# A two-layer transformer with a scan branch: each round's projection ahead of the round's states on TensorE

### What is the reference?

```python
proj = jnp.concatenate([h_ctx, h_lat], axis=1) @ w_in
u, qa, ka, va, qn, kn, vn, gates = jnp.split(proj, splits, axis=-1)
ssm_ctx, ssm_lat = s5_bidirectional(cpart(u), lpart(u), ...)   # linear recurrence, both directions
gqa_lat = gqa_latent(qa, ka, va ...); na_lat = neighborhood_attention(qn, kn, vn ...)
y_lat = gated_merge([glu(ssm_lat, w_glu), gqa_lat, na_lat], lpart(gates), w_branch, w_out)
x = x + g1 * y_lat
x = x + g2 * moe_ffn(modulate(rmsnorm(x, norm2_g), sh2, sc2), ...)
```

### What was edited?

On TensorE, the projection of a round moves from behind that round's `st` to ahead of it; in round 8 the four projections that stood behind the loop move ahead of the last `st`. The order of jobs in `tile_jobs`, which gives the bank of each, is changed in the same way. ScalarE, VectorE and GpSimd keep their order.

```diff
@@ tile_jobs
         for q in range(NQ + 1):
             names += [(l, "wt", q, 0), (l, "wt", q, 1)] if q < NQ else []
+            names += fill[1 + q:2 + q] if q < NQ - 1 else fill[NQ:IN_LOOP] if q == NQ else []
             names += [(l, "st", q - 1)] if q else []
-            names += fill[1 + q:2 + q] if q < NQ - 1 else []
-        names += fill[NQ:IN_LOOP]
@@ TensorE
                             full(job, ins)
+                    for job in fill[1 + q:2 + q] if q < NQ - 1 else fill[NQ:IN_LOOP] if q == NQ else []:
+                        projection(job, c0)
                     if q:
                         o = q - 1
                         job = (l, "st", o)
@@
                         full(job, ins)
-                    if q < NQ - 1:
-                        projection(fill[1 + q], c0)
-                for job in fill[NQ:IN_LOOP]:
-                    projection(job, c0)
```

### What does the profiler show before the change?

The page is one execution under the profiler, slowest core; times in us unless marked ns, Lnnn a source line. Parts: engine busy times, 40 slices in busy tenths (PEclk is TensorE's granted clock), DMA queues, the critical chain, the costliest instruction groups (busy, mean ns, idle before and its releaser), DMA issues.

```text
span 1784.4 us, 39455 instructions
## 1 busy us (share of the span) xinstructions
PE 1662.3 (93%) x15972; PEld 1059.0 (59%) x15972; DVE 787.0 (44%) x1901; ACT 464.5 (26%) x1025; POOL 302.4 (17%) x296
## 2 busy tenths in 40 slices
PE   5999998889999999999999988999798999899996
PEld 2467555554444444477777756676556888655653
DVE  3578864660110111544444468688656111423222
ACT  4011212552000000344444450111035000333332
POOL 0004341880000000201111120044347000000000
PEclk9999998999999999999999998998679999999997
DMA  9410459509211153389999864115580346799995
GB/s 390 132 68 24 136 224 342 102 1 359 112 71 71 71 213 117 157 288 389 391 384 392 326 265 119 47 53 198 193 195 25 129 171 258 275 396 416 406 405 232
DMA packets 106729, 381.20 MB, mean 214 GB/s; under 512 B 40784, under 2 KB 60496, under 8 KB 68752
## 3 DMA queue, kind: packets, MB, share of 16 engines
q1 hardware_dynamic: 86832, 335.45, 50.4%
q0 software_dynamic: 5648, 33.16, 5.4%
q10 hardware_dynamic: 14128, 10.85, 2.3%
HBM read 360.55 MB, written 29.36 MB: 219 GB/s over the span
## 4 chain that ended last, share of the span: by engine, by line
PE 74%; DVE 8%; DMA 6%; POOL 4%; issue 3%; ACT 2%; SPq 2%; ACTq 0%; DVEq 0%; POOLq 0%
PE tile_ps L708 61%; PE out_ps L708 6%; PE turn_ps L708 5%; POOL arena L2257 3%; SPq L596 2%; DMA h<-in_wpack 2%; DMA vn<-in_wpack 2%; PE turn_ps L1039 1%; DVE arena L2076 1%; DMA x<-in_xT 1%; DMA ring<-in_wpack 1%; DVE arena L2168 1%; DVE smx L2058 1%; ACT arena L1526 1%; PE tile_ps L933 0%
## 5 line engine op out<-in xcount | busy, mean ns | idle before, releaser
L708 PE MATMUL tile_ps<-h,ring 128*128 128x512 f32 (+1 forms) x1312 | 478.2, 520 | 4.1 <-ACT h L1292 3.8
L708 PEld LDWEIGHTS tile_ps<-h,ring 128*128 128x128 f32 x1312 | 254.8, 195 | 211.0 <-issue 193.5
L708 PE MATMUL tile_ps<-arena,ring 128*128 128x512 f32 (+1 forms) x704 | 235.3, 486 | 2.4 <-issue 2.4
L708 PEld LDWEIGHTS tile_ps<-arena,ring 128*128 128x128 f32 x704 | 133.6, 190 | 95.3 <-issue 86.3
L708 PE MATMUL tile_ps<-arena 128*32 128x256 f32 (+2 forms) x2896 | 164.4, 336 | 9.3 <-DMA arena<-u_scratch 4.0
L2257 POOL TENSOR_SCALAR arena<-arena,smx 128x512 f32<-128x512 f32 (+1 forms) x96 | 129.1, 1363 | 71.2 <-DVE smx L2064 70.7
L708 PEld LDWEIGHTS tile_ps<-arena 128*32 128x32 f32 (+1 forms) x2896 | 112.8, 119 | 45.4 <-issue 10.6
L1498 ACT ACTIVATE arena<-tile_ps 128x512 f32<-128x512 f32 (+1 forms) x56 | 27.5, 491 | 347.3 <-PE tile_ps L708 347.3
L2098 DVE TENSOR_TENSOR arena<-tile_ps,arena 128x512 f32<-128x512 f32 (+1 forms) x32 | 17.9, 558 | 212.2 <-PE tile_ps L708 212.2
L708 PE MATMUL out_ps<-arena 64*128 64x64 f32 (+2 forms) x1032 | 95.9, 350 | 11.0 <-issue 10.7
L708 PEld LDWEIGHTS out_ps<-arena 64*128 64x128 f32 (+2 forms) x1032 | 76.9, 216 | 18.8 <-issue 18.1
(11 more groups left out here) (367 smaller groups left out, 2293.4 us busy)
## 6 DMA issues: line engine op xcount, KB each, us to landing
ring<-in_wpack SPq DMA_DIRECT2D x176, 1024.0 KB, 8.6
arena<-in_wpack SPq DMA_DIRECT2D x58, 1024.0 KB, 15.4
h<-in_wpack SPq DMA_DIRECT2D x14, 1024.0 KB, 20.5
qa<-in_wpack SPq DMA_DIRECT2D x11, 1024.0 KB, 15.4
qn<-in_wpack SPq DMA_DIRECT2D x11, 1024.0 KB, 17.0
kn<-in_wpack SPq DMA_DIRECT2D x11, 1024.0 KB, 18.6
vn<-in_wpack SPq DMA_DIRECT2D x11, 1024.0 KB, 20.0
arena<-sorted_in POOLq DMA_DIRECT2D x19, 256.0 KB, 8.5
```

The source lines that it names most:

```text
L708: return nc.tensor.matmul(out, lhsT, rhs, start=start, stop=stop)
```

### How long did it take before?

| what | us |
|---|---|
| median of 3 runs (1763.99 to 1778.78) | 1774.29 |
| the profiled execution / its span | 1786.03 / 1784.4 |
| PE busy | 1662.3 (93%) |
| DVE, ACT, POOL busy | 787.0, 464.5, 302.4 |
| PE busy in 60 to 150 us (the rounds of layer 0) | 87.94 of 90.00 |
| idle of PE before the matmuls of `tile_ps` out of `arena` alone (x2896) | 9.3, of it 4.0 until DMA arena<-u_scratch |
| idle of PE before the transposes of L933 until DVE L1997 | 5.1 |

### What did the forecast say?

TensorE was taken to bound the kernel (busy 87.94 of 90.00 us from 60 to 150 us). Terms 19 + 22 + 4 - 6 = 39 us slower gave 1813 us, range 1796 to 1830.

### Faster or slower?

The kernel now needs 3.6% more time.

The changed kernel took 1839.68 us as the median of 6 runs (1826.55 to 1854.17), beside 1767.99 us (1763.88 to 1778.78) for the kernel before. These medians are 71.7 us apart; the ratios from here on compare fast runs alone and so leave out the run of 1854.17 us and, in the second set, one of the kernel before at 2417.49 us. That ratio is 1.036, 95% interval 1.0325 to 1.0396, about 64 us more. In a second set of runs it was 1.0321 (1.0255 to 1.0388), about 57 us. The two profiled executions lie closer together than that (spans of 1825.0 and 1784.4 us): the one of before (1786.03 us) is longer than any of its six timed runs, the one of after (1826.55 us) is the shortest of its six.

A forecast was written before the change was run, and what follows sets the result against it.

The forecast's parts named there:

- The late start, 19 us and 22 us: Last round: four projections ahead of the last states delay VectorE's chain by 19 us in layer 0, 22 in layer 1.
- The named waits: After the last states, TensorE idles for GpSimd's coefficients (9.4 us) and then for the carry (no size given).
- The gain of 6 us from filled waits: Before the states' matmuls: of 9.3 us idle, 4.0 until u came back from DRAM, 6 us gained for both layers.
- The clock, 2 us a layer: On TensorE: idling lowers the granted clock, costing an estimated 2 us a layer, 4 us in the sum.
- The other side, a chain that runs faster without GpSimd: VectorE's chain absorbs the scan's delay, filled waits remain as gain: about 1768 us; within 1% was given 0.05.
- Nothing gives it back: Rounds after the first readout follow TensorE, so nothing was seen that recovers the lost time; no size of its own.

### Why was the prediction wrong in size and right in its main cause?

It said slower, 39 us in all: 41 us for a late start of the scan, 4 us for a lower clock, less 6 us gained from idle time that the moved work fills. The kernel is slower by a ratio of 1.036 (1.0325 to 1.0396), 64 us, past the end of the stated range; a second set of runs gave 1.0321, 57 us.

The step that failed is the gain. In a round TensorE transposes scan weights, multiplies the states of the round before and does one projection. The prediction held that swapping a round's projection with its states only moves work and can only fill idle time, and counted 6 us for it. The swap opened new waits, and the rounds became longer: by 9.1 us in layer 0, against 0.5 us shorter in layer 1. A second term, the clock's 4 us, was too small: 9.4 us were lost right behind the new waits.

The main cause is the late start of the scan. The scan is a chain of VectorE's that begins when TensorE has computed the last of eight blocks of states, and GpSimd's readout coefficients begin there too. With the four projections of the values (vn) ahead of the last states and the rounds in their old order, the kernel took 1.0237 of the time before (1.02 to 1.0274); with those four put back and the rest of the change kept, 1.0031 (0.9995 to 1.0066). TensorE takes its work in order: it idled for 9.55 us for GpSimd's coefficients while 14.3 us of projections that need nothing from GpSimd stood behind them. Before, it had the four projections, 27.8 us, to do while VectorE scanned; now it does them first and then has too little.

- **The late start, 19 us and 22 us: right.** From the last but one states to the first readout the layers lost 19.0 and 22.9 us. VectorE's chain, 42.3 us by the prediction, took 42.2 us after (182.19 to 224.41). From the last states to the first readout of layer 0 it is 42.4 to 42.5 us in every trace in which TensorE waits for it: with one, two or four projections ahead. The named waits came as well, 9.55 us for GpSimd's coefficients and 9.20 us for the carry in layer 0.
- **The gain of 6 us from filled waits: wrong, and by the traces of the other sign.** The idle time before the states did fall from 9.3 to 1.0 us. But the projection had also covered ScalarE's copy of the scan weights, which holds the banks of the next transposes: 10 waits, 8.2 us in all, appear there. VectorE, whose steps take states that come a projection later, is waited for 9.8 us against 2.0. The run with the rounds' part alone (the four projections put back) put all this at 5.5 us, an interval of -1 to +12 us, in place of the 6 us gained.
- **The clock, 2 us a layer: too small.** The prediction gave no row for it. From the first readout to the coefficients of the next round layer 0 took 19.6 us in both traces of the changed kernel against 14.0 before, layer 1 15.2 against 11.4: 5.7 and 3.8 us, at a granted clock of 0.70 and 0.65 against 1.00. The Trainium skill, "TensorE: Matmul & The Clock Gate", section "What's actually happening", says that the lower level is the default and that activity lifts it; the 48 matmuls at 5.39 us behind a wait and at 2.93 us without one agree. Over the whole stretch from the first readout to attention layer 0 took 115.1 and 126.0 us against 106.6, with no more idle time in it (stretch less TensorE's busy time: 5.2 and 4.9 us against 6.0). What goes beyond the 5.7 us, 2.9 and 13.8 us, came at a lower clock near 300 us, behind waits of 1.7 and 1.0 us that the kernel before has too (1.5 and 2.0), so it is not shown to come from the change. In layer 1 that stretch took 94.6 and 95.8 us, against 102.7 in the trace of before, at a clock of 0.73, and 88.2 at 0.87 with the four projections put back.
- **That a higher clock alone would give this back is not shown.** With matmuls that nothing reads in the waits, the readouts ran at the full clock, 3.4 and 3.8 us came back right behind them, and the kernel took 1.0391 (1.0329 to 1.0453). GpSimd's next coefficients then started sooner and collided with VectorE, whose instructions in layer 0's stretch took 88.0 us against 72.9, and the waits moved to VectorE and ScalarE (12.6 us of idle time in the stretch, against 5.2).
- **The other side, a chain that runs faster without GpSimd: did not happen.** GpSimd is released by the same states, so both moved together and collided as before: VectorE's 128x512 multiplications and sums took 1.6 to 1.9 us while GpSimd ran (the first one 1.06) and 0.69 us afterwards. This agrees in kind with the Trainium skill, "SBUF — State Buffer", section "SBUF: two separate sides". It says that a VectorE operation with two inputs in SBUF and a GpSimd operation that reads SBUF exclude each other on a shared pair of ports for a whole instruction.
- **Nothing gives it back: borne out by the times of the whole kernel.** The measured loss, 57 to 64 us, is more than the 41.9 us of the late start. In the two traces the distance shrinks by 8 us behind each layer's peak (35.6 us at the start of layer 0's attention, 27.3 at the start of layer 1; 48.5 us at layer 1's first readout, 40.4 at its attention). Both stretches are long in that trace of before, 752.1 and 102.7 us; the kernel with the four put back took 746.6 and 88.2 us there.

By the traces the terms are 41.9 us for the late start, 8.6 for the rounds and 9.4 for the clock right behind the new waits: 60 us, beside 57 and 64 measured. What stays open is how they add. The kernel with the four projections ahead and the rounds in their old order shows the late start (41.9 us) and that clock loss (9.7 us) in its trace, which is of its longest run, but was timed at 42 us (35 to 49). Where some 10 us of it come back is not shown. It is open too why the two parts, timed alone, make 47 us where the whole makes 57 or 64; the intervals of the 57 and of the parts are wide enough to meet, those of the 64 hardly.

### What carries over to other kernels?

Ask of each independent piece of work on an in-order engine which chain on other engines it covers. Work that stands behind the last producer of a chain is its cover; moved ahead of it, it becomes the chain's delay, less the slack there was (here 5.5 and 3.2 us) and less what the producer no longer waits or runs slowly (3.1 and 1.4 us). Of 27.8 us that leaves 19.2 and 23.2; 19.0 and 22.9 were measured. A wait that is filled by moving work is worth its few us only if the place the work came from does not open a wait: swapping two neighbours in a loop changes what stands before and after both.

### What was not expected of the hardware?

The same changed kernel, with the same waits and the same work, took 115.1 us in one execution and 126.0 us in another for one stretch, at granted clocks of 0.83 and 0.74. The stretch runs from the first readout of layer 0 to its attention. The idle time just ahead of it was the same, and so was the idle time in it within 0.3 us. The two were alike for the first 96 us of it; then, behind the same two waits of 1.5 to 1.7 and 1.0 us, the clock stayed low for some 25 us in one and for some 50 us, up to attention, in the other. What the clock took right behind the long new waits repeated within 0.1 us. A term for the clock that is read from one trace can be wrong by more than ten us.
